# Fourteen input projections with high and low activations side by side, and two reorderings, in a two-block transformer kernel

### What does this kernel compute?

```python
u = rmsnorm(h, mix_norm[i])
b_g, c_g, v_c, q_c, kv_c, k_r, g_conv, g_mla = jnp.split(u @ w_in[i], split_pts, axis=-1)
y_conv = short_conv_branch(b_g, c_g, v_c, conv_w[i], w_conv_out[i])
y_mla = mla_branch(q_c, kv_c, k_r, q_norm[i], kv_norm[i], w_uq[i], w_ukv[i],
                   w_mla_out[i], cos, sin)
merged = jax.nn.sigmoid(g_conv) * y_conv + jax.nn.sigmoid(g_mla) * y_mla
h = h + merged @ w_o[i]
```

```python
proj = x @ w_in
q, kc, vc, ks, vs, kw, vw, gates = jnp.split(proj, cuts, axis=-1)
gates = jax.nn.sigmoid(gates.astype(f32)).reshape(B, S, G, HPG, 3).transpose(0, 2, 3, 1, 4)
```

### What was edited?

Units 0 to 13 of the projections (c 0-1, v 2-3, b 4-5, g_conv 6-9, g_mla 10-13) go through `side_by_side`: per k tile one 512-column matmul (high weight x both activations) and one 256-column matmul (low weight x high activation), into two banks a unit, two units under way. ACT copies the right half of each result to SBUF (`copy_low`), DVE adds the left half (`joined`) and goes on from there. The other parts: the query rotation writes four products to `x32` and combines them after the next unit's split; in the last tile of the first expert stage the two splits for later units go behind the tile's own steps; the gate columns of the sparse attention are multiplied piece by piece ahead of the first projection instead of after six of them; the counts of warming matmuls in the expert router are 8 and 6 instead of 5 and 9; PE's three register loads are spread over three tiles; GpSimd's copies of token runs wait for a later tile; and a few semaphores follow.

```diff
+        def low_half(u):
+            j = 2 * (u % 2)
+            if u < 2:
+                return conv_c[:, j:j + 2, :]
+            if u < 4:
+                return conv_z[:, j:j + 2, 2:T + 2]
+            if u < 6:
+                return (act_gate[:], x32[:, 6:8, :])[u - 4]
+            return (g_conv, g_mla)[(u - 6) // 4][:, 2 * ((u - 6) % 4):2 * ((u - 6) % 4) + 2, :]
+        def high_half(u):
+            return psa[:, 2 * (u % 2):2 * (u % 2) + 2, 0:T]
...
@@ GpSimd, copy_runs
                 for run in range(1, EG):
+                    pool.wait_ge(moe_turned, layer * TILES + run + 1)
...
@@ ACT, moe
                     silu(n)
-                    if more or not last:
+                    if more:
                         split_hi()
...
-                    if more or not last:
+                    if more:
                         split_hi()
                     hidden_hi(n)
-                    if more:
+                    if more or not last:
                         split_hi()
...
@@ ACT, projections
-                units(2)
+                def copy_low(first):
+                    def copied(j):
+                        b = 2 * ((first + j) % 2)
+                        act.activation(low_half(first + j), psa[:, b:b + 2, T:2 * T], ACT.Copy).then_inc(low_copied, 1)
+                    return copied
+                units(2, copy_low(0))
...
-                units(4)
+                units(4, copy_low(2))
...
-                units(4)
+                units(4, copy_low(6))
...
-                units(4)
+                units(4, copy_low(10))
...
             token_norm(1, scattered, turn_rest, split=True)
-
+            split_hi()
...
@@ DVE, projections
-                units(2, lambda j: times_rstd(conv_c[:, 2 * j:2 * j + 2, :], pair(j)))
+                def joined(u):
+                    dve.wait_ge(low_copied, seen.more(low_copied))
+                    dve.tensor_tensor(low_half(u), high_half(u), low_half(u), ALU.add).then_inc(evac, 1)
+                    settle()
+                def scaled(first):
+                    def after(j):
+                        joined(first + j)
+                        times_rstd(low_half(first + j), low_half(first + j))
+                    return after
+                units(2, scaled(0))
...
-                    step(dve.tensor_tensor(z, pair(2 + j), c, ALU.mult))
-                    return times_rstd(z, z)
+                    joined(2 + j)
+                    step(dve.tensor_tensor(z, z, c, ALU.mult))
+                    times_rstd(z, z)
...
-                    step(dve.tensor_tensor(c, pair(j), c, ALU.mult))
-                    return times_rstd(c, c)
+                    joined(4 + j)
+                    step(dve.tensor_tensor(c, low_half(4 + j), c, ALU.mult))
+                    times_rstd(c, c)
...
-                units(4, lambda j: times_rstd(g_conv[:, 2 * j:2 * j + 2, :], pair((2 + j) % 4)))
+                units(4, scaled(6))
...
-                units(4, lambda j: times_rstd(g_mla[:, 2 * j:2 * j + 2, :], pair((2 + j) % 4)))
+                units(4, scaled(10))
...
+                turned_q = q_rot.rearrange("p (i e) t -> p i e t", e=2)
+                r1_cos, r2_sin, r2_cos, r1_sin = (x32[:, 2 * i:2 * i + 2, :] for i in range(4))
                 def query(j):
...
-                    step(combine(first, ALU.subtract))
-                    dve.tensor_tensor(rope_a[:], r2, c, ALU.mult)
-                    step(dve.tensor_tensor(rope_b[:], r1, s, ALU.mult))
-                    return combine(second, ALU.add)
+                    for dst, r, table in ((r1_cos, r1, cos1), (r2_sin, r2, sin1), (r2_cos, r2, cos1),
+                                          (r1_sin, r1, sin1)):
+                        ins = dve.tensor_tensor(dst, r, table.unsqueeze(1).broadcast_to([P, 2, T]), ALU.mult)
+                    return ins
                 units(1, query)
-                units(3, None)
+                units(1, None)
+                settle()
+                for to, a, b, combined in ((first, r1_cos, r2_sin, ALU.subtract), (second, r2_cos, r1_sin, ALU.add)):
+                    for e, part in enumerate((first, second)):
+                        dve.tensor_tensor(turned_q[to, :, e, :], a[part], b[part], combined)
+                units(2, None)
...
@@ PE
+            def side_by_side(units, operand):
+                for u in units:
+                    settle(2 if u == 0 else 1)
+                    s = take()
+                    for j in range(2):
+                        out = psa[:, 2 * (u % 2) + j, :]
+                        for k in range(KD):
+                            hi, lo = parts(s, (2 * k + j) * P, (2 * k + j + 1) * P)
+                            pe.matmul(out, hi, operand[2][:, :, k, :], start=k == 0, stop=False, skip_group_check=True)
+                            ins = pe.matmul(out[:, 0:T], lo, operand[0][:, k, :], start=False, stop=k == KD - 1,
+                                            skip_group_check=True)
+                    ins.then_inc(unit_done, 1)
+                    pending.append(evac)
...
-                keep_warm(5, psd_of(3))
+                keep_warm(8, psd_of(3))
...
-                keep_warm(9, psd_of(3))
+                keep_warm(6, psd_of(3))
...
-                        pe.wait_ge(group_known, seen.more(group_known))
-                        second = [pe.value_load(second_block[0:1, run:run + 1], min_val=0, max_val=1)
-                                  for run in range(EG - 1)]
                     turn(n - 1)
                     gate_up(n, 1)
+                    if n == 1:
+                        pe.wait_ge(group_known, seen.more(group_known))
+                    if n < EG:
+                        second.append(pe.value_load(second_block[0:1, n - 1:n], min_val=0, max_val=1))
                     down(n - 1)
...
-                dense(2, KD, 2, x)
+                side_by_side(range(2), x)
...
-                dense(4 + 8, KD, 2, x, bank=2)
+                side_by_side(range(2, 14), x)
...
             token_norm(turn_rest)
-            seen.more(even_normed, 2)
+            w_gates = small("w_gates").rearrange("p (k c) -> p k c", k=KD)
+            for j, piece in enumerate(PIECES):
+                ready = (even_normed, odd_normed)[j % 2]
+                pe.wait_ge(ready, seen.more(ready))
+                for k in range(*piece):
+                    for tt in range(TT):
+                        ins = pe.matmul(psd[:, 0, tt * 48:(tt + 1) * 48], h[:, k, tt * P:tt * P + P], w_gates[:, k, :],
+                                        start=k == 0 and tt == 0, stop=k == KD - 1, skip_group_check=True)
+            ins.then_inc(pe_to_act, 1)
...
             dense(2 + 4, KD, 2, x, first_wait=STARTS)
             settle(3)
-            w_gates = small("w_gates").rearrange("p (k c) -> p k c", k=KD)
-            for tt in range(TT):
-                for k in range(KD):
-                    ins = pe.matmul(psa[:, 2, tt * 48:(tt + 1) * 48], h[:, k, tt * P:tt * P + P], w_gates[:, k, :],
-                                    start=k == 0, stop=k == KD - 1, skip_group_check=True)
-            ins.then_inc(pe_to_act, 1)
```

More of the change, by code:

```diff
@@ L580, in two_blocks @@
         gates_ready, gates_out, group_known = sem("gates_ready"), sem("gates_out"), sem("group_known")
+        mix_known = sem("mix_known")
         counted, runs_copied = sem("counted"), sem("runs_copied")
@@ L676, in _ @@
                 sp.wait_ge(even_normed, 2 * 3 + half + 1)
-                sp.wait_ge(odd_normed, 2 * 2 + half + 1)
+                sp.wait_ge(odd_normed, 2 * 3 + half + 1)
                 sp.dma_start(out[:, 4 * half:4 * half + 4, :], h[:, 4 * half:4 * half + 4, :]).then_inc(stored, 16)
@@ L817, in scale_and_shift @@
                                              scale=small("ln_g")[:, c:c + 1], bias=small("ln_b")[:, c:c + 1])
+                    ins.then_inc(odd_normed, 1)
+                    shifted = seen.more(odd_normed)
                     if split:
-                        step(ins)
-                    else:
-                        ins.then_inc(odd_normed, 1)
+                        act.wait_ge(odd_normed, shifted)
                 def high(j):
@@ L1064, in _ @@
             act.wait_ge(pe_to_act, seen.more(pe_to_act))
-            act.activation(nsa_gates, psa[:, 2, 0:96].rearrange("p (a c) -> p a c", a=2),
-                           ACT.Sigmoid).then_inc(act_out, 1)
+            act.activation(nsa_gates, psd[:, 0, 0:96].rearrange("p (a c) -> p a c", a=2),
+                           ACT.Sigmoid).then_inc(mix_known, 1)
             units(1 + 2 + 1)
@@ L1400, in _ @@
                 split_x([(0, 4)], conv_c, x_hi, x_lo)
+                turned_q = q_rot.rearrange("p (i e) t -> p i e t", e=2)
+                r1_cos, r2_sin, r2_cos, r1_sin = (x32[:, 2 * i:2 * i + 2, :] for i in range(4))
                 def query(j):
-                    c = cos1.unsqueeze(1).broadcast_to([P, 2, T])
```

(19 more changed lines are left out.)

### What does the profiler show before the change?

The page is one execution under the profiler, slowest core; times in us unless marked ns, Lnnn a source line. Parts: engine busy times, 40 slices in busy tenths (PEclk is TensorE's granted clock), DMA queues, the critical chain, the costliest instruction groups (busy, mean ns, idle before and its releaser), DMA issues.

```text
span 2008.9 us, 34438 instructions
## 1 busy us (share of the span) xinstructions
PE 1969.5 (98%) x12986; PEld 1775.3 (88%) x12986; DVE 1434.0 (71%) x1812; ACT 1099.2 (55%) x1449; POOL 33.6 (2%) x37
## 2 busy tenths in 40 slices
PE   9999999999999999999999999999999999999999
PEld 7999998989988999999988999888888788997887
DVE  6666876666667766786666667685788877568886
ACT  6444645454447544545545446434677643646775
POOL 0000000000000000000000000000100011001000
PEclk9999999999999999999999999999999999999999
DMA  7655554346554655555345556352799744027993
GB/s 280 200 185 187 178 196 148 130 157 196 184 185 161 192 185 187 191 184 171 115 164 179 188 188 191 123 163 69 277 367 366 288 126 139 9 96 307 367 368 140
DMA packets 89662, 388.03 MB, mean 193 GB/s; under 512 B 10096, under 2 KB 10096, under 8 KB 74832
## 3 DMA queue, kind: packets, MB, share of 16 engines
q1 hardware_dynamic: 88992, 383.87, 55.9%
q0 software_dynamic: 560, 2.67, 0.3%
HBM read 385.45 MB, written 1.05 MB: 192 GB/s over the span
## 4 chain that ended last, share of the span: by engine, by line
PE 89%; DVE 5%; ACT 2%; issue 2%; DMA 1%; DVEq 1%; SPq 0%; ACTq 0%
PE psa L1897 36%; PE psd L1897 19%; PE psa L1994 16%; PE psa L1995 8%; DMA raw<-weights 1%; DVE w_lo L1142 1%; PE psa L2522 1%; PE psa L2195 1%; DVEq L1127 1%; PE psd L1939 1%; PE psd L2531 1%; PE psa L2100 0%; PE psd L2049 0%; DVE x_both L1155 0%; PE psd L2215 0%
## 5 line engine op out<-in xcount | busy, mean ns | idle before, releaser
L1142 DVE TENSOR_TENSOR w_lo<-raw,w_hi 128x1024 fp32r<-128x1024 f32 x500 | 593.4, 1229 | 128.3 <-ACT w_hi L758 125.9
L1897 PE MATMUL psa<-x_both,w_hi 128*128 128x256 f32 x1984 | 366.3, 287 | 9.2 <-DVE x_both L1147 4.2
L758 ACT ACTIVATE w_hi<-raw 128x1024 fp32r<-128x1024 f32 x250 | 262.7, 1051 | 181.4 <-PE psa L1897 179.5
L1897 PEld LDWEIGHTS psa<-x_both,w_hi 128*128 128x128 f32 x1984 | 313.1, 194 | 13.3 <-DVE x_both L1155 5.6
L1897 PE MATMUL psa<-x_both,w_lo 128*128 128x256 f32 x992 | 282.4, 285 | 0.0
L760 ACT ACTIVATE w_hi<-raw 128x1024 fp32r<-128x1024 f32 x250 | 261.3, 1045 | 3.5 <-DMA raw<-weights 3.5
L1994 PE MATMUL psa<-x_both,w_hi 128*128 128x512 f32 x704 | 248.4, 395 | 4.1 <-DVE x_both L1155 1.7
L1994 PE MATMUL psa<-y_both,w_hi 128*128 128x512 f32 x704 | 249.6, 396 | 1.6 <-DVE y_both L1155 1.6
L1897 PE MATMUL psa<-w_hi,slots_x 128*128 128x512 f32 x640 | 204.8, 401 | 0.0
L1995 PE MATMUL psa<-x_both,w_lo 128*128 128x256 f32 x704 | 197.7, 281 | 0.0
L1995 PE MATMUL psa<-y_both,w_lo 128*128 128x256 f32 x704 | 196.8, 280 | 0.0
(11 more groups left out here) (402 smaller groups left out, 3452.4 us busy)
## 6 DMA issues: line engine op xcount, KB each, us to landing
raw<-weights SPq DMA_DIRECT2D x500, 512.0 KB, 5.0
raw<-weights SPq DMA_DIRECT2D x60, 1024.0 KB, 5.3
raw_y<-weights SPq DMA_DIRECT2D x36, 1024.0 KB, 5.2
x<-weights SPq DMA_DIRECT2D x18, 1024.0 KB, 4.9
h<-x_in SPq DMA_DIRECT2D x1, 1024.0 KB, 5.2
result<-h SPq DMA_DIRECT2D x2, 512.0 KB, 2.9
sml<-smalls POOLq DMA_DIRECT2D x1, 831.0 KB, 10.3
cst<-consts POOLq DMA_DIRECT2D x1, 747.5 KB, 7.7
```

What stands on the lines that cost most here:

```text
L758: act.activation(w_hi[:, s, UNIT_HALVES[0]], raw[:, s, UNIT_HALVES[0]], ACT.Copy).then_inc(hi_done, 1)
L1142: dve.tensor_tensor(w_lo[:, s, c], raw[:, s, c], w_hi[:, s, c], ALU.subtract).then_inc(lo_done, 1)
L1897: ins = pe.matmul(out, lhs, rhs, start=first and n == 0, stop=last and n == 2, skip_group_check=True)
```

### How fast was the old version?

| what | value |
| --- | --- |
| median of 3 runs | 2005.53 us (2005.04 to 2006.02) |
| the profiled execution | 2010.71 us, span in the trace 2008.9 us |
| PE busy | 1969.5 us (98%) |
| DVE busy | 1434.0 us (71%) |
| ACT busy | 1099.2 us (55%) |
| POOL busy | 33.6 us (2%) |
| chain that ended last, by engine | PE 89%, DVE 5%, ACT 2%, issue 2%, DMA 1% |
| mean granted clock of PE | 0.99 |

### What happened to the run time?

Change in run time: -0.4%.

The kernel after the change takes 1998.32 us (median of 7 runs, 1994.70 to 2000.25) against 2005.53 us (median of 7 runs, 2003.93 to 2006.49): 7.2 us or 0.4% less, ratio 0.996, 95% interval 0.9949 to 0.9972. The forecast was 15.5 us less (1990 us, range 1983 to 1998), so the measured time lies 0.3 us above the slow end of its range. In the later comparisons the kernel before took 2005.77 and 2005.80 us, so that medians from different comparisons can be set side by side to some tenths of a us.

What follows compares the result with a forecast made beforehand. PE was taken to set the end almost everywhere. Gains of 5.9 - 1.5 + 4 + 2.5 + 3 = 13.9 us, plus 2 us for the clock, gave 1990 us, range 1983 to 1998.

Steps and rivals of the forecast that it cites:

- Step 1: Fourteen projections: a 512- and a 256-column matmul replace three of 256, saving 0.21 us a unit, 5.9 us over 28 units.
- Step 2: Projections: twelve additions add 8.3 us to DVE's 50.97 in 69.12 us and fit on average; 1.5 us charged over both layers.
- Step 3: Query rotation releases DVE ahead of the next weight split; most of PE's 4.3 us wait for w_lo goes, counted 4 us.
- Step 4: First expert stage's last tile loses most of its 2.9 us wait (2.5 us); gate matmuls move into the normalization's wait (3 us).
- The strongest way to the other side: All 28 projection units wait for ACT's copy and DVE's add: 39 us less gains of 16, about 2028 us; slower 0.04.

### Why was the prediction right in direction and twice too large?

**The main cause.** The fourteen projections, the largest part of the change, cost time instead of saving it. Put alone into the kernel before they took it from 2005.80 to 2010.22 us (4.4 us slower), and the kernel after with only them put back took 1993.79 us against 1998.32 us (4.5 us faster). The joined matmuls do save time; the copies and additions that they need cost more, because DVE, which adds the halves, had almost no free time in the part of the stretch where PE had to wait for an addition. What made the whole change faster are its other parts, worth 12.0 us (2005.80 to 1993.79 us). 12.0 less 4.5 us is 7.5 us; measured in one comparison, the whole change gave 7.2 us (2005.53 to 1998.32 us). The forecast had 4.4 us of gain for the projections and 9.5 us, with 2 us more for the clock, for the other parts; so its miss of 8.3 us comes from the projections, 8.9 us worse than forecast. That the other parts came out near their sum is partly luck, as one of them was put 3.7 us too low and two together 3.0 us too high (steps 3 and 4).

**Step 1, that joined matmuls stream faster: right, and rightly sized.** The forecast took 0.21 us a unit and 5.9 us over 28 units from the feed-forward's trips. With ACT's copies and DVE's additions left out the kernel took 1988.69 us, 5.1 us less than with three matmuls per product; in the traces the stretch was 2.7 to 2.8 us shorter in each layer, 5.5 us in all. There nine joined units in a row started 5.55 us apart (241.45 to 291.37 us), which is what the forecast had, against 5.76 us of the old form.

**Step 2, that DVE has room for the additions: this is the step that failed.** The forecast put 8.3 us of additions beside 50.97 us of DVE work in 69.12 us, found that they fit on average, and charged 1.5 us over both layers. The copies and additions cost 9.6 us (1998.32 with them, 1988.69 us without). The average hid two parts: before the change DVE was busy 27.84 of 30 us in the first part (234 to 264 us, where the gains of the low-rank parts, the products and the convolution taps fall) and 25.66 of 41 us in the second. In the first part almost nothing more fits. After the change DVE was again busy 27.75 of 30 us there, and PE stood: 2.07 us in one layer and 1.65 us in the other at the seventh unit, for the halves of the fifth. ACT had copied its half 6.2 us before DVE added it, so it was DVE that was late. Copies and additions were left out together, so how much of the 9.6 us is each one's was not measured. The price of one addition was right: 0.69 us in the trace, 14 in a layer, 9.7 us of DVE. The Trainium skill, in "VectorE: DVE Perf Modes" (The TRN2 errata), gives 691 ns for an fp32 tensor_tensor addition of 512 elements; the trace agrees, with 692 ns for these additions. The Trainium skill, in "Perfetto Trace Analysis" (Optimization Strategy), says that a kernel can have several regimes, with another engine the most contended in each; in this stretch PE led in both parts before the change (30.00 of 30 and 41.00 of 41 us), so no such change shows here, and what differed is how close DVE came to PE.

The place where two units under way would hurt, the convolution taps, was named in the forecast and the wait was there. But it was only in part a matter of order: with the taps moved behind the addition, that wait of 3.7 us over both layers went, 2.1 us of it came back at the next two units, and the time (1997.22 us) could not be told from that of the kernel after. In the trace of the first layer the order explains 1.4 of the 4.6 us that copies and additions cost there. A second price was not in the forecast at all: behind the last unit the copy and the addition stand in a row ahead of all that follows. With the projections changed alone the query unit started 16.5 us behind the last projection where it had been 15.1 us, and PE waited 3.5 us in each layer for the low weights of that unit, where it had waited 2.1 us before.

**Step 3, the query rotation: right, and worth more than was said.** The forecast counted 4 us. With the old rotation put back the kernel after took 2006.00 us, 7.7 us more. The wait in front of the query unit fell from 4.3 to 0.7 us over both layers; the rest is that the changed projections made this wait longer (6.9 us), so the rotation also saved what they would have cost there, and that the clock no longer falls behind it: before, the granted clock was 0.82 in the stretch from 318 to 324 us and 0.89 in the next six us; after the change it was 1.00 in both.

**Step 4, the end of the expert stage and the gate matmuls: right in kind, half the size.** The forecast counted 2.5 and 3 us; with both put back the kernel took 2000.85 us, about 2.5 us more. The wait of the last tile (2.9 us) did go. The gate matmuls did not hide: the wait that they were to fill was 1.8 us long, and they had taken 3.5 us at a granted clock of 1.00. The transposes ahead of the first projection ended 1.8 us before it in the trace of before and 4.9 us before it in that of after; so the 3.5 us that the gates no longer take behind six projections were bought with 3.1 us here. That points to the last tile for most of the 2.5 us, but the two were not put back one by one, so the split stays open.

**The rest.** Of the 11.9 us between the projections alone (2010.22 us) and the whole change, the query rotation takes 7.7 and the expert end with the gates 2.5 us; 1.7 us are left for the warming matmuls, the spread register loads and the copies of GpSimd, and for the scatter of the medians. They were not tried alone.

**The strongest way to the other side,** that every one of 28 units waits for the copy and the addition, did not happen: only one unit in each layer waited. But its direction held for the projections: it priced the copies and additions at 39 us, and they cost 9.6 us, which is more than the 5.1 us that the joined matmuls saved.

### What carries over to other kernels?

Before work is moved to a second engine, look at that engine's busy time in short pieces of the stretch and not in its mean: here 51 of 69 us hid 30 us with almost no room, and 9.7 us of additions a layer, with their copies, cost 4.8 us a layer where the matmuls saved 2.6 us. Look also at what comes right behind the last of the moved pieces, where nothing hides them: here that was 1.4 us a layer. A change of several parts should be taken apart part by part, since here one part's loss was paid by the gain of another.

### What did the runs show of the hardware?

The saving of the joined matmuls is larger than their columns say, as these are the same: 0.36 us for three of 256 columns, 0.345 us for one of 512 and one of 256 (264.60 to 265.98 us, four pairs). The Trainium skill, in "TensorE: Matmul & The Clock Gate" (Back-to-back issue gap), has N/2.4 + 2.5 ns for an isolated gap at full clock; an estimate by that is 0.328 and 0.325 us, a difference of 0.003 us. The traces here show 0.015 us, and the measurement decides. A joined unit also has 32 weight loads in place of 48; whether the saving comes from these was not tried.

The clock does not fall behind every wait. After the 2.07 us wait in the first layer five joined pairs took 3.3 us (granted clock 0.74 in 258 to 264 us; the lower of its levels, 1.2 GHz, for that while) where five at 0.345 us take 1.7 us, which cost another 1.6 us; after the 1.65 us wait at the same place in the second layer they took about 0.345 us from the second pair on. The kernel after in 258 to 264 us (us, then busy time of PE, PEld, DVE, ACT and POOL, granted clock of PE, DMA share, GB/s), and its seventh unit in the second layer:

```profile
258.00:264.00 6.00, 3.93 (x15) 3.09 (x14) 5.62 (x7) 3.74 (x5) 0.00 (x0) 0.74 0.51 172
```

```profile
886.31 0.49 PE L1980 MATMUL psa<-x_both,w_hi 128*128 128x512 f32 x1 [1.65 <-DVE act_gate L1378]
886.64 0.28 PE L1981 MATMUL psa<-x_both,w_lo 128*128 128x256 f32 x1
886.76 0.40 PE L1980 MATMUL psa<-x_both,w_hi 128*128 128x512 f32 x1
```

Executions of one and the same kernel differ along with the granted clock: those of the kernel after lay between 1994.70 us at a mean of 0.995 and 2000.25 us at 0.992.
